# Splitting the last two expert gathers of each layer into u rows and v rows, with channel-major values

## The edit

The last two gathers of each layer's last step are issued as two gathers of u rows (4 KB each), followed by two of v rows, by indices 2i and 2i + 1 into the table seen as half rows. The values of all other gathers end one accumulation; its copy is turned by TensorE behind the last but one broadcast, in one accumulation with a product that brings the residual in. The values of the last two gathers are multiplied with the v rows as weights (eight matmuls of 128x128 weights and 4 or 2 columns each), so that they come channel-major, and VectorE adds them for the tokens of these gathers alone. Matmuls that only keep TensorE busy are placed otherwise, and pw1 waits for both parts of its input.

```diff
@@ -87,8 +87,9 @@
 COLS = 4
 PAD = 60
 H_AT = 7
+LAST = 2
 REST_AT = 6
-WARM_AT_END = {11: 1, 12: 1, 13: 1, 14: 2}
+WARM_AT_END = {11: 1, 12: 1, 13: 1}
 
 CONSTS = [("conv_cols", 5 * KC), ("lat_gain", QCH + KVCH), ("col_gain", 2), ("gm_bias", 4 * SLOT),
           ("halo", 1), ("set_mask", 2 * SETS), ("group_sel", 2 * GROUPS), ("tok_mask", 4 + 4), ("v_gain", 4),
@@ -174,6 +175,7 @@
         NSTEP = sum(STEPS)
         idx = sb("idx", [P, NSTEP, GROUPS], I32)
         gate_t = sb("gate_t", [P, NSTEP, GROUPS])
+        idx_half = sb("idx_half", [P, 2, 2, LAST], I32)
         gate_w = sb("gate_w", [P, 2, GROUPS * COLS])
         dots = sb("dots", [P, NSTEP * GROUPS])
         acts = sb("acts", [P, NSTEP * GROUPS])
@@ -340,6 +342,10 @@
         def queries_of(layer):
             return q_heads[:, 0:LISTS * SLOTS[layer]].rearrange("p (l k) -> p l k", k=SLOTS[layer])
 
+        def y_view(layer):
+
+            return bank[2][:, 0:D * SLOTS[layer] // P].rearrange("p (c t k) -> p t c k", t=P // SLOTS[layer], k=SLOTS[layer])
+
         def conv_tile(c):
             return conv_prod[:, c % 4, :].rearrange("p (t k) -> p t k", k=TAPS)
 
@@ -454,9 +460,16 @@
 
                             pool.wait_ge(S(f"part{PARTS - 1}"), 2 + layer)
                         r = gather_rows(layer, q)
-                        pool.indirect_dma_start(uv[n % UV][0:r, :], None, t[f"uv{layer}"],
-                                                bass.IndirectOffsetOnAxis(ap=idx[0:r, sg, q:q + 1], axis=0)
-                                                ).then_inc(S(f"uv_landed{n % UV}"), 16)
+                        last = step == STEPS[layer] - 1 and m >= GROUPS - LAST
+                        if last:
+                            halves = t[f"uv{layer}"].rearrange("r (h d) -> (r h) d", d=D)
+                            pool.indirect_dma_start(uv[n % UV][0:r, 0:D], None, halves,
+                                                    bass.IndirectOffsetOnAxis(ap=idx_half[0:r, layer, 0, m - GROUPS + LAST:m - GROUPS + LAST + 1], axis=0)
+                                                    ).then_inc(S(f"uv_landed{n % UV}"), 16)
+                        else:
+                            pool.indirect_dma_start(uv[n % UV][0:r, :], None, t[f"uv{layer}"],
+                                                    bass.IndirectOffsetOnAxis(ap=idx[0:r, sg, q:q + 1], axis=0)
+                                                    ).then_inc(S(f"uv_landed{n % UV}"), 16)
                         if m == (2 if step else REST_AT - 1):
 
                             pool.wait_ge(S("gate_ready"), sg + 1)
@@ -466,6 +479,12 @@
                                                gate_t[:, sg, :].unsqueeze(2).broadcast_to([P, GROUPS, COLS]),
                                                tok_mask[layer].unsqueeze(1).broadcast_to([P, GROUPS, COLS]),
                                                ALU.mult).then_inc(S("gate_spread"), 1)
+
+                for j, (n, q) in enumerate(gathers(layer, STEPS[layer] - 1)[GROUPS - LAST:]):
+                    r = gather_rows(layer, q)
+                    pool.indirect_dma_start(uv[n % UV][0:r, D:2 * D], None, t[f"uv{layer}"].rearrange("r (h d) -> (r h) d", d=D),
+                                            bass.IndirectOffsetOnAxis(ap=idx_half[0:r, layer, 1, j:j + 1], axis=0)
+                                            ).then_inc(S(f"v_landed{j}"), 16)
 
 
         def slab_ready(pe, n):
@@ -503,7 +522,7 @@
 
         def multiply_normed(pe, name, g):
 
-            pe.wait_ge(S(f"n{g}_h"), 1)
+            pe.wait_ge(S(f"n{g}_h"), 2 if g == 2 else 1)
             multiply(pe, name, 0, h_win, range(4))
             pe.wait_ge(S(f"n{g}_h"), 2)
             multiply(pe, name, 0, h_win, range(4, 7))
@@ -603,6 +622,30 @@
                 for tile in range(P // slots):
                     a = pe.matmul(bank[0][tile * slots:(tile + 1) * slots, 0:width], wv[:, n % WV, at:at + slots],
                                   uv[n % UV][:, D + width * tile:D + width * (tile + 1)], start=first_one, stop=last_one)
+                a.then_inc(S("uv_used"), 1)
+
+            slot_chunks = D * slots // P // P
+
+            def rows_turned(x):
+
+                for c in range(slot_chunks):
+                    both = bank[2][:, c * P:(c + 1) * P]
+                    pe.matmul(both.rearrange("p (t k) -> p t k", k=slots), ident[:, :],
+                              x.rearrange("p (t c) k -> p t c k", c=slot_chunks)[:, :, c, :], start=True, stop=False)
+                    if c == 0:
+                        pe.wait_ge(S("y_out"), layer + 1)
+                    a = pe.matmul(both, y_tok[:, c * P:(c + 1) * P], ident[:, :], start=False, stop=True)
+                a.then_inc(S("rows_turned"), 1)
+
+            def last_value(n, q, j):
+
+                pe.wait_ge(S("wv_ready"), n + 1)
+                pe.wait_ge(S(f"v_landed{j}"), 16 * (layer + 1))
+                per = PER_GATHER[layer]
+                for ch in range(KC):
+                    at = (LAST * ch + j) * per
+                    a = pe.matmul(bank[1][:, at:at + per], uv[n % UV][:, D + ch * P:D + (ch + 1) * P],
+                                  wv[:, n % WV, PAD:PAD + per], start=True, stop=True)
                 a.then_inc(S("uv_used"), 1)
 
             if layer:
@@ -638,19 +681,17 @@
                     nxt = work[m + 1] if m + 1 < GROUPS else gathers(layer, step + 1)[0] if step + 1 < STEPS[layer] else None
                     if nxt:
                         broadcast(*nxt)
-                    if layer == 0 and step == STEPS[0] - 1 and m in WARM_AT_END:
+                    last_step = step == STEPS[layer] - 1
+                    if layer == 0 and last_step and m in WARM_AT_END:
                         keep_warm(pe, WARM_AT_END[m], 1)
-                    value(n, q, step == 0 and m == 0, nxt is None)
-            if layer == 0:
-                keep_warm(pe, 1, 1)
-
-            pe.wait_ge(S("y_out"), layer + 1)
-            for c in range(D * slots // P // P):
-                a = pe.transpose(bank[2][:, c * P:(c + 1) * P], y_tok[:, c * P:(c + 1) * P], ident[:, :])
-            a.then_inc(S("y_turned"), 1)
-            if layer == 0:
-                keep_warm(pe, 1, 1)
-
+                    if layer == 0 and last_step and nxt is None:
+                        keep_warm(pe, 2, 0)
+                    if last_step and m == GROUPS - LAST:
+                        rows_turned((x_own if layer else x_win)[:, :, :])
+                    if last_step and m >= GROUPS - LAST:
+                        last_value(n, q, m - GROUPS + LAST)
+                    else:
+                        value(n, q, step == 0 and m == 0, last_step and m == GROUPS - LAST - 1)
         @block.tensor
         def _(pe):
             pe.wait_ge(S("c_ones"), 1)
@@ -863,6 +904,9 @@
             def indices(step):
                 sg = STEPS[0] * layer + step
                 act.wait_ge(S("idx_by_expert"), sg + 1)
+                if step == STEPS[layer] - 1:
+                    for half in range(2):
+                        act.activation(idx_half[:, layer, half, :], bank[3][:, GROUPS - LAST:GROUPS], ACT.Copy, bias=float(half), scale=2.0)
                 act.activation(idx[:, sg, :], bank[3][:, 0:GROUPS], ACT.Copy).then_inc(S("idx_ready"), 1)
 
             def gates(step):
@@ -923,6 +967,10 @@
                         exps(step + 1)
                         indices(step + 1)
                         gates(step + 1)
+                    if step == STEPS[layer] - 1 and m == GROUPS - LAST:
+                        act.wait_ge(S("uv_used"), n)
+                        width = D * slots // P
+                        act.activation(y_tok[:, 0:width], bank[0][:, 0:width], ACT.Copy).then_inc(S("y_out"), 1)
                     act.wait_ge(S("dotted"), n + 1)
                     act.activation(acts[:, n:n + 1], dots[:, n:n + 1], ACT.Gelu_apprx_tanh).then_inc(S("gelued"), 1)
                     act.wait_ge(S("gelued"), n + 1)
@@ -933,9 +981,6 @@
                         act.wait_ge(S("wv_zero"), 1)
                     act.activation(wv[:, n % WV, PAD:PAD + COLS], gate_w[:, sg % 2, COLS * q:COLS * (q + 1)], ACT.Copy,
                                    scale=acts[:, n:n + 1]).then_inc(S("wv_ready"), 1)
-            act.wait_ge(S("uv_used"), GROUPS * (STEPS[0] * layer + STEPS[layer]))
-            width = D * slots // P
-            act.activation(y_tok[:, 0:width], bank[0][:, 0:width], ACT.Copy).then_inc(S("y_out"), 1)
 
         @block.scalar
         def _(act):
@@ -1178,15 +1223,27 @@
                         dve.tensor_tensor(rest[i][0:rows, :], rest[i][0:rows, :], stack[i][0:rows, :], ALU.subtract).then_inc(S(f"rest{n}"), 1)
                 for step in range(STEPS[layer]):
                     products(step)
-                dve.wait_ge(S("y_turned"), layer + 1)
-                tiles = P // SLOTS[layer]
-                y = bank[2][:, 0:D * SLOTS[layer] // P].rearrange("p (c t k) -> p t c k", t=tiles, k=SLOTS[layer])
```

(25 more changed lines are left out.)

## What the kernel has to compute

```python
def peer_layer(h, w_q, sub_keys, expert_u, expert_v):
    def retrieve(xb):
        q = (xb @ w_q).reshape(T, PEER_HEADS, 2, PEER_HALF)
        ...
        idx = jnp.take_along_axis(cand_i.reshape(T, PEER_HEADS, PEER_TOPK * PEER_TOPK), best_pos, axis=-1)
        gate = jax.nn.softmax(best_s, axis=-1).astype(xb.dtype)
        act = jax.nn.gelu(jnp.einsum('thkd,td->thk', expert_u[idx], xb))
        return jnp.einsum('thk,thkd->td', gate * act, expert_v[idx])
...
for layer in range(DEPTH):
    ...
    h = rms_norm(x, ffn_norm[layer])
    x = x + peer_layer(h, peer_w_q[layer], peer_sub_keys[layer], peer_u[layer], peer_v[layer])
```

## The kernel as it stood

| | us |
|---|---|
| median of 3 runs (lowest to highest) | 481.7 (481.16 to 481.9) |
| the profiled execution: its own time | 478.52 |
| its span on the slowest core (cores: 470.0 to 476.7) | 476.7 |
| PE busy, weight loads (PEld) busy | 343.7 (72%), 115.2 (24%) |
| DVE, ACT, POOL busy | 238.6 (50%), 132.3 (28%), 116.1 (24%) |
| share of the gathers' DMA in the chain that ended last | 37% |

### Its profile

The page is one execution under the profiler, slowest core; times in us unless marked ns, Lnnn a source line. Parts: engine busy times, 40 slices in busy tenths (PEclk is TensorE's granted clock), DMA queues, the critical chain, the costliest instruction groups (busy, mean ns, idle before and its releaser), DMA issues.

```text
span 476.7 us, 4933 instructions; the slowest of 8 cores (470.0 to 476.7 us)
## 1 busy us (share of the span) xinstructions
PE 343.7 (72%) x1683; PEld 115.2 (24%) x1683; DVE 238.6 (50%) x607; ACT 132.3 (28%) x356; POOL 116.1 (24%) x178
## 2 busy tenths in 40 slices
PE   6999978767967488765877667699865282956664
PEld 4433533433111011101111111255532111111100
DVE  3613573676633855366643344439544457644442
ACT  3133461663211232113211111144341432211111
POOL 3210000060433125220532330007203340533200
PEclk9999989978876669565965778999995565675555
DMA  8999999999999999999999999499993999999993
GB/s 219 318 329 329 333 326 326 320 325 320 338 342 265 349 331 337 298 326 330 324 327 316 311 332 329 124 274 334 338 343 113 285 343 339 334 340 334 340 318 122
DMA packets 27018, 146.37 MB, mean 307 GB/s; under 512 B 3184, under 2 KB 3312, under 8 KB 14704
## 3 DMA queue, kind: packets, MB, share of 16 engines
q0 software_dynamic: 13600, 98.57, 63.3%
q1 hardware_dynamic: 13392, 47.47, 30.9%
HBM read 145.90 MB, written 0.13 MB: 306 GB/s over the span
## 4 chain that ended last, share of the span: by engine, by line
DMA 38%; PE 30%; DVE 19%; ACT 6%; issue 3%; POOL 2%; SPq 0%; DVEq 0%; POOLq 0%; ACTq 0%
DMA sb_arena<-uv,sb_idx 37%; PE bank L604 7%; PE wide L499 6%; DVE sb_junk L1168 4%; PE wide L594 3%; PE bank L663 2%; POOL sb_arena L457 2%; DVE sb_arena L1373 2%; DMA sb_ring<-w_in 2%; PE bank L665 1%; PE bank L680 1%; PE wide L680 1%; ACT sb_wv L934 1%; DVE sb_arena L350 1%; PE wide L684 1%
## 5 line engine op out<-in xcount | busy, mean ns | idle before, releaser
L1168 DVE SCALAR_TENSOR_TENSOR sb_junk<-wide,sb_arena 128x1024 bf16<-128x1024 f32 x96 | 117.5, 1224 | 143.6 <-DMA sb_arena<-uv,sb_idx 105.2
L604 PE MATMUL bank<-sb_arena,sb_wv 128*64 128x512 f32 (+1 forms) x512 | 125.5, 702 | 69.7 <-ACT sb_wv L934 69.2
L457 POOL DMA_INDIRECT sb_arena<-uv,sb_idx x96 | 92.1, 959 | 263.7 <-PE bank L604 171.2
L594 PE MATMUL wide<-sb_stack,sb_sel 96*128 96x512 bf16 x192 | 79.5, 508 | 6.3 <-ACT sb_stack L885 6.3
L927 ACT ACTIVATE sb_acts<-sb_dots 128x1 f32<-128x1 f32 x96 | 19.6, 204 | 198.8 <-DVE sb_junk L1168 198.3
L604 PEld LDWEIGHTS bank<-sb_arena,sb_wv 128*64 128x64 f32 (+1 forms) x512 | 21.9, 151 | 136.6 <-ACT sb_wv L934 131.1
L499 PE MATMUL wide<-sb_ring,sb_h_win 128*64 128x256 f32 (+1 forms) x384 | 40.4, 402 | 7.5 <-DMA sb_ring<-w_q 2.9
L594 PEld LDWEIGHTS wide<-sb_stack,sb_sel 96*128 96x128 bf16 x192 | 12.6, 107 | 96.9 <-issue 81.3
L934 ACT ACTIVATE sb_wv<-sb_gate_w,sb_acts 128x4 f32<-128x4 f32 x96 | 28.7, 299 | 3.1
L499 PEld LDWEIGHTS wide<-sb_ring,sb_h_win 128*64 128x64 f32 (+1 forms) x384 | 21.6, 133 | 21.1 <-DMA sb_ring<-w_q 4.6
L575 PE MATMUL bank<-sb_consts,sb_scratch 128*128 128x16 f32 x12 | 3.3, 355 | 26.0 <-DVE sb_scratch L1149 26.0
(11 more groups left out here) (238 smaller groups left out, 341.6 us busy)
## 6 DMA issues: line engine op xcount, KB each, us to landing
sb_ring<-w_q SPq DMA_DIRECT2D x32, 512.0 KB, 19.5
sb_ring<-pw SPq DMA_DIRECT2D x24, 512.0 KB, 14.7
sb_ring<-w_in SPq DMA_DIRECT2D x8, 512.0 KB, 19.0
sb_ring<-w_out SPq DMA_DIRECT2D x8, 512.0 KB, 21.7
sb_ring<-w_in SPq DMA_DIRECT2D x8, 336.0 KB, 9.9
sb_keys<-keys SPq DMA_DIRECT2D x2, 1024.0 KB, 17.8
sb_arena<-uv,sb_idx POOLq DMA_INDIRECT x96, 19.7
sb_arena<-xT SPq DMA_DIRECT2D x2, 640.0 KB, 6.4
```

Source lines behind the costliest of these rows:

```text
L457: pool.indirect_dma_start(uv[n % UV][0:r, :], None, t[f"uv{layer}"], bass.IndirectOffsetOnAxis(ap=idx[0:r, sg, q:q + 1], axis=0)).then_inc ...
L594: a = pe.matmul(wide[n % 2][:, cols], sel[layer][:, col * P:(col + 1) * P], stack[which][:, cols], start=True, stop=True)
L604: a = pe.matmul(bank[0][tile * slots:(tile + 1) * slots, 0:width], wv[:, n % WV, at:at + slots], uv[n % UV][:, D + width * tile:D + width ...
L1168: dve.scalar_tensor_tensor(out=junk[:, :], in0=wide[n % 2][:, :], scalar=1.0, in1=uv[n % UV][:, 0:D], op0=ALU.mult, op1=ALU.mult, accum_ou ...
```

## On the chip

New time over old: 1.0071, so slower.

The changed kernel takes 485.07 us where the one before, run beside it, takes 480.92: the ratio is 1.0071, 95% interval 1.005 to 1.0091, or about 3.4 us more. The medians are over all runs, the ratio over the fast ones alone, without those in which a die ran longer at a lower clock. The forecast was 482.8 us, +1.1, with a range of 480.0 to 485.2; the measured time lies just inside its upper end.

The account below looks back on a forecast made before the run. The kernel was taken as bound, at both retrieval ends, by the last gather, then a serial TensorE, ScalarE and VectorE tail. Layer 0 +0.7, layer 1 +0.4 and a little for queues: about +1.1, so 482.8 us, 480.0 to 485.2.

Parts of the forecast that it names:

- Price of the matmuls: Channel-major values, both layers: eight fp32 matmuls with 128x128 weights, 2 to 4 columns, take 2.0 us at full clock, 3.4 at half.
- Layer 0's tail: Last broadcast to pw1: turn and residual 2.6 us, values 2.0, padding 0.9, values 2.0, VectorE 0.3; ends 315.9 against 314.66.
- doubtful overlap: End of layer 0: the loss of 315.9 against 314.66 was counted as only +0.7 us.
- denser work: End of layer 1: it may raise the clock, so the second run of values takes 2.0 to 3.4 us.
- Layer 1: Its end: v rows near 468.9, values 3.4 then 2.0 to 3.4, then 0.2: 474.5 to 475.9 against 474.49; counted +0.4 us.
- The gathers: DMA queues: bytes stay the same; weight slabs released by earlier u rows share queues with v rows, a little more time.
- The way to the other side: Both layers: loads overlap better, clock rises early, eight matmuls 1.7 us, first run hidden: 479.3 us; chance of faster 0.30.

## Afterwards

### Why the prediction was right on the side and too small

**The main cause.** The forecast was 1.1 us slower, and 3.4 were measured; 485.07 us lies 0.13 us inside the range of 480.0 to 485.2. The change replaces token-major values, copy and turn by fp32 matmuls with full 128x128 weights, one after the other on TensorE behind the last landings, where nothing else hides them, and by a turn that carries the residual; and the first 28 records of the next projection, pw1, whose matmuls it doesn't touch, run in part at half clock. The same split of the gathers with the old token-major values, copy, turn and padding was 1.7 us faster than before (ratio 0.9964, 0.993 to 0.9999); with the whole change the kernel was 3.4 us slower (1.0071, 1.005 to 1.0091). Layer 0 carries most of it: with the change there alone the kernel was 2.2 us slower than before (1.0046, 1.0013 to 1.0079). At its end, from the last broadcast to pw1, it is 5.34 us with the split alone on the two cores compared, and 7.69 with the whole change on the slowest core (6.93 to 8.08 on seven cores); pw1's first 28 records then take 3.24 and 4.93 us. At the end of layer 1, from the same landing to the last add, it is 8.91 us with the split alone and 12.54 with the whole change on the slowest core, where the 16 matmuls take 6.63 us by themselves. The two token-major runs that they replace took 1.08 and 1.13 us.

**Price of the matmuls.** A run of eight matmuls with 128x128 weights and 2 to 4 columns was forecast at 2.0 us at full clock and 3.4 at half. They took 1.68 (105 ns for each of 16 records) and 3.3 (6.63 us for 32 records, 207 ns each). The half-clock price held; the full-clock one was 0.3 us too high for each run. The rows that the forecast rests on, 0.60 us for one such matmul at half clock and 0.6 for two at full, would have given 4.8 and 2.4 us for eight; that a run goes faster than single matmuls was assumed, and came true. The Trainium skill, in "TensorE: Matmul & The Clock Gate", section "LDWEIGHTS (loading the stationary operand)", prices a weight load in ns at its columns over 1.2, which gives an estimate of 107 ns for 128. The pace of the records agrees at full clock, with one in 105 ns, though a load's own record lasts 192 ns there and overlaps the next; at half clock the pace is 207 ns.

**Layer 0's tail.** From the last broadcast to pw1 7.8 us were summed up, and 7.69 were measured on the slowest core, against 6.54 before. The close fit is partly luck: the turn took 2.71 us for a forecast of 2.6, the two runs of values 3.38 for 4.0, and the last small steps 0.63 for 0.3. The prediction then cut its own +1.2 to +0.7 for doubtful overlap; on the slowest core there was no overlap from 310.73 to 318.42, and the cut was wrong.

**The step that failed: the clock behind the tail.** The prediction asked only whether denser work would raise the clock ahead of the values; it didn't ask what the new tail would do to the clock after them. The first 28 records of pw1 went from 3.24 us on all eight cores to 4.93 or more on all eight: 1.7 us that stand in no term of the sum. On the slowest core the granted clock was 1.00 while the values ran, and 0.50 from 320 to 322 us, within these records. With the change in layer 0 alone they were slow on all cores (4.77 to 6.12 us); with the change in layer 1 alone, or with the gathers split alone, they took 3.24 on all cores. So the fall comes with the new work on TensorE at the end of layer 0. That work differs from the old in three ways at once: the values, the turn, and the padding, of which the old tail had 0.70 and 0.60 us in its waits. (pw1 also waits for both parts of its input now.) The wait right ahead of pw1 is hardly longer (0.64 us idle for 0.54). With 0.97 us of padding put behind the values again, the records were back at 3.17 us on four of eight cores, so that there the missing padding was part of the cause. On the other four the clock had fallen inside the second run of values, with TensorE busy throughout that run, and the kernel as a whole gained nothing that its times show (1.0063 of before for 1.0083, with intervals that overlap). How much of the fall is due to the values and how much to the turn stays open.

**Layer 1.** Two steps of this term failed. The first run of values was to start when its v rows land, near 468.9 us. On the slowest core the last gather of whole rows landed at 468.70, but the values began only at 474.33: its dot product, GELU and weighting, the last token-major values (1.08 us), a broadcast (0.97) and the turn (1.71) stood before them, one after the other, and the sum had none of these. The v rows had landed by then: the DMA moved 2 GB/s from 474 to 481 us. And the values were put at 5.4 to 6.8 us, as the clock might rise, with +0.4 us counted in all; on six of eight cores, the slowest among them, it stayed at half, for 6.63 or 6.97 us. Still, layer 1 alone could not be told from before (1.0012, 0.9979 to 1.0045). In its profiled execution the clock rose on five cores (3.69 to 4.20 us for the values), but not on the slowest; why it cost so little isn't shown. With padding ahead of the values in layer 1 five cores also had 3.54 to 4.20 us, and the kernel was 1.0039 of before (1.0002 to 1.0075). Even then the form wins next to nothing: from the landing of the v rows to the last add it took 4.13 us at full clock, and 4.37 at half clock with token-major values, copy, turn and adds behind the same kind of landing.

**The gathers.** The prediction counted a little for weight slabs that share the queues with v rows. No run shows such a loss: with the split alone the slabs are released by the u rows too, and that kernel was the fastest of all that were run.

**The way to the other side.** The prediction's strongest rival had eight matmuls at 1.7 us in both layers, the first run hidden under the last landing, and over 1 us saved in each layer. In layer 0 the runs did take 1.68 and 1.70 us on the slowest core, but nothing hid the first of them, and the tail was 1.15 us longer than before. What the split alone gained came without these matmuls.

### What to carry to other kernels

Splitting a last transfer so that the dependent work of its first half hides behind the second paid off by itself here (0.9964 of before, 0.993 to 0.9999); a change that bundles it with another form of the product should be tried part by part. A matmul whose big operand is the weights costs its weight load (here 0.21 us at full clock and 0.41 at half for fp32 weights of 128x128, with four and two columns to multiply). So the token-major way can be the shorter one: two runs of values, the copy and the turn took 1.08, 1.11, 0.39 and 0.70 us at half clock at the end of layer 1, where the channel-major values took 6.63. Price such a run at both clock levels, and look at the block behind it as well as at the run. Where padding stood in a wait, count its removal as a part of the change.

### What the hardware showed that was not expected

TensorE's granted clock can fall while the engine is busy without a gap. In one stretch of 2 us (core 1 of the kernel with padding behind the last values of layer 0, 314 to 316 us), with matmuls busy 2.00 and weight loads busy 2.00 us, it was granted 0.58 on average, and 0.50 in the next 2 us. In the 2 us before it had been 1.00, with matmuls busy 2.00 and weight loads 1.90. What ran in the stretch was fp32 matmuls with 128x128 weights and 4 columns. Gathers of half rows (4 KB a row) moved no slower than the rest on the core looked at. While nothing but half rows was left to move in layer 1, from 468.7 to 473 us, the DMA of the slowest core of the changed kernel showed:

```profile
DMA packets 450, 1.62 MB, mean 376 GB/s; under 512 B 55, under 2 KB 55, under 8 KB 450
```

That stands beside a mean of 303 GB/s over its whole span.
